# Four more quads of seven products in a decoder layer's projections, set in adjoining pairs

## The chip, the cores and the metric

The kernel runs on one core of a Trainium2 chip. The metric is the time of one execution in device microseconds (us); the number given for a kernel is the median of its runs. The engines are called PE (matrix products), PEld (its weight loads), DVE (vector), ACT (scalar), POOL and SP (which only issues transfers here). A window or a start time counts from the first instruction of the profiled execution.

## What is computed

One decoder layer over 256 tokens of width 2048, in float32. An input projection `h @ w_in` gives the queries, keys and values of three parallel token mixers (differential attention, retention, attention into a memory) and their gates. Each mixer's output goes through a projection of its own, is multiplied by a sigmoid gate, and the three are summed; then an output projection with a residual, and a gated feed-forward with a residual.

```python
h = rms_norm(x, attn_norm_g)
da_q, da_k, da_v, r_q, r_k, r_v, r_g, m_q, gates = split(h @ w_in)
o_da, o_ret, o_mem = diff_attention(...), retention(...), memory_attention(...)
g_da, g_ret, g_mem = split(gates)
merged = (sigmoid(g_da) * (o_da @ w_o_da) + sigmoid(g_ret) * (o_ret @ w_o_ret)
          + sigmoid(g_mem) * (o_mem @ w_o_mem))
x = x + merged @ w_out
hf = rms_norm(x, ffn_norm_g)
x = x + (silu(hf @ w_ffn_gate) * (hf @ w_ffn_up)) @ w_ffn_down
```

## The kernel before

All large products are made to near-float32 precision out of three passes: each operand is split into a rounded part and a rest (`w_hi`, `w_lo` for a weight, `hT_hi`, `hT_lo` for an activation), and hi\*hi, hi\*lo and lo\*hi are accumulated in PSUM. One pass is one matmul of 128x128 against 128x512.

**Quads.** Weights arrive in pairs: one transfer of 512 KB brings two blocks of 128x512 into `raw`, a ring of four pairs (`RING = 4`). A *quad* is two pairs, the same 256 rows of the weight for two neighbouring groups of 512 columns. Both of them serve two blocks of 128 tokens, so a quad is a 2x2 by 2x2 product of blocks. A plain quad ("n") makes it with eight block products, 24 matmuls. A fast quad ("S") makes it with seven, as in Strassen's method (Winograd's form), 21 matmuls. For that it needs combinations of the activations, which are made once ahead of the stage (`p_cmb_hi`, `r_cmb_hi` and their rests, for the quads of rows 4 to 7), and four sums of its weight blocks, which are made for each quad.

**What the engines do for a pair or a quad.** For a pair of a plain quad ACT copies `raw` to `w_hi` (line 546) and DVE subtracts to get `w_lo` (line 992). For a fast quad DVE first makes the four sums (lines 1183, 1185, 1186 in the projection; 1392 to 1395 in retention's branch; 1484 to 1487 in the output projection), then `w_lo` of the first pair (992) and of one half of the second (998); ACT meanwhile rounds the four sums (`p_hi`, line 697; `r_hi`), and DVE subtracts these for the rest of the sums (line 1190; 1399; 1491). The sums have two buffers, used in turn. PE starts a fast quad when both pairs' `w_lo` are there, makes three products from them (nine matmuls), then waits for the rest of the sums (`block_sum_lo`), and makes four products from these (twelve matmuls).

**How far ahead.** ACT and DVE go through the pairs in the order of use. In the step of pair x they prepare pair x+4: ACT's copy waits until PE has used pair x (`pair_used`), and the transfer of a pair into `raw` waits until DVE has split the pair four before it (`lo_done`), in SP's queue.

**Units.** The last part of the input projection consists of four units of eight quads, numbered 0 to 3 here (`PJ_KIND`, `PJ_K`; two groups of 512 columns each, positions 0 to 7). Retention's branch has two units (`RB_KIND`, `RB_K`), in each of them eight quads of its gate and then eight pairs of `w_o_ret`. `PJ_K` and `RB_K` say which rows of the weight stand at each position; a fast one must be among 4 to 7. The output projection has two units of the same kind (`OUT_KIND = ('nnnnSnSn', 'nnnSnSSn')`), which stay.

**Between units.** When the last fast quad of a projection unit is done, ACT copies one PSUM bank (`project_first`, line 684) and DVE makes four additions (`project_products`, lines 1197 to 1200) in the step of pair 13, and in that of pair 15, when the unit's last product is done, two more (`project_added`, lines 1206 and 1209). All these stand in DVE's order between its work for the next unit's pairs: in front of the additions the splits of pairs 14 and 15 of this unit and of pair 0 of the next, between them those of pairs 1 and 2, behind them that of pair 3, then the sums of the first fast quad. ACT scales the unit before (`project_scaled`, line 691) in the step of pair 10 of units 1 to 3, in front of the copy of pair 14.

Of the kernel before, what the change touches and what calls it, by code (L numbers as in the profile page):

```python
# [64 lines left out]
ALIGN = 8  # L65
SUM_PART = (2, 4, 6, 9, 11, 13)
N0, S0W, S0T, S1W, S1T, S2W, S2T, N1, S3W, S3T, S4W, S4T, S5W, S5T, D0, D1, D2, D3 = range(PARTS)
RB_KIND = ("nnSnSnSn", "nSnSSnSn")
RB_K = ((0, 1, 4, 2, 5, 3, 6, 7), (0, 4, 1, 5, 6, 2, 7, 3))
RB_BLOCKS, RB_Q0 = (0, 3, 7), 4  # L70
G_PJ = G_PROJ + 32
PJ_KIND = ("nnSnSnSn", "nnSnSnSn", "nnSnSnSn", "nnSnSnSn")
PJ_K = ((0, 1, 4, 2, 5, 3, 6, 7), (0, 1, 4, 2, 5, 3, 6, 7), (0, 1, 4, 2, 5, 3, 6, 7), (0, 1, 4, 2, 5, 3, 6, 7))
PJ_BLOCKS = tuple("".join(PJ_KIND[:r]).count("S") for r in range(5))
PJ_UNITS = 4
HEAD_SLOTS = 7
# [19 lines left out]
def program(nc, x, mem, positions, w_in, da_q_norm_g, da_k_norm_g, da_lambda_q1, da_lambda_k1,  # L96
# [6 lines left out]
    with ExitStack() as ctx:  # L103
# [212 lines left out]
        def fast_index(r, pos):  # L316

            return RB_BLOCKS[r] + RB_KIND[r][:pos].count("S") if RB_KIND[r][pos] == "S" else None

        def branch_pair(y):  # L320

            r, n = divmod(y, 24)
            if y >= 48 or n >= 16 or RB_KIND[r][n // 2] == "n":
                return None, 0
# [17 lines left out]
        def project_index(r, pos):  # L342

            return PJ_BLOCKS[r] + PJ_KIND[r][:pos].count("S") if PJ_KIND[r][pos] == "S" else None

        def project_pair(y):

            r, n = divmod(y, 16)
            if y >= 16 * PJ_UNITS or PJ_KIND[r][n // 2] == "n":
                return None, 0  # L350
# [30 lines left out]
        def _(sp):  # L381
            def load(w, row0, col0, g, s):

                if not (isinstance(g, int) and g < RING):
                    sp.wait_ge(lo_done, g - RING + 1)
                sp.dma_start(raw[:, s % RING], tiles(w, row0, col0)).then_inc(loaded[s % RING], 16)
# [46 lines left out]
            for r in range(PJ_UNITS):  # L433
                for n in range(16):
                    load(w_in2, 2 * P * PJ_K[r][n // 2], (2 * r + n % 2 + 4) * NCOL, G_PJ + 16 * r + n, n)
            for gate, wo, g0 in ((GATE_MEM, w_o_mem, G_MB), (GATE_DA, w_o_da, G_DB)):
# [3 lines left out]
            for r in range(2):  # L440
                for n in range(16):
                    load(w_in2, 2 * P * RB_K[r][n // 2], GATE_RT + (2 * r + n % 2) * NCOL, G_RB + 24 * r + n, n)
                for c in range(2):
# [1282 lines left out]
        def _(pe):  # L1726
# [8 lines left out]
            def pair(g, s, hi, lo, k0, p, first, last, col=None):  # L1735

                pe.wait_ge(lo_done, g + 1)
                if col is not None:
                    pe.wait_ge(col_lo, col)
                for k in range(2):  # L1740
                    for t in range(TB):
                        e = three_passes(s, hi, lo, k0, p, k, t, first, last)
                return e
# [83 lines left out]
            def project_plain(r, pos):  # L1827
                for h in range(2):
# [3 lines left out]
                    if pos == 0 and r > 0:  # L1832
                        pe.wait_ge(block_u, r)
                    pair(g, g, hT_hi, hT_lo, 2 * PJ_K[r][pos], 2 * (r % 2) + h, pos == 0, pos == 7).then_inc(pair_used, 1)

            def project_fast(r, pos):
                g, q, j = G_PJ + 16 * r + 2 * pos, PJ_K[r][pos], project_index(r, pos)
                a, b, n, i = g % RING, (g + 1) % RING, j % 2, q - 4
                first, last = j == PJ_BLOCKS[r], j == PJ_BLOCKS[r + 1] - 1
                (c0, c1), (d0, d1, d2, d3) = p_direct[r], p_temps[r]  # L1840
                if first and r == 0:
                    pe.wait_ge(M["lo"], MEM_H)
                    pe.wait_ge(p_split, 8)
                if first and r > 0:
                    pe.wait_ge(p_added, 2 * r)

                def combined(c):
                    return p_cmb_hi[:, i, c, :], p_cmb_lo[:, i, c, :]

                pe.wait_ge(lo_done, g + 2)  # L1850
                product(d0, *block_a(0, 2 * q), w_hi[:, a, 0, :], w_lo[:, a, 0, :], first, last)
                product(c0[:, 0, :], *block_a(0, 2 * q + 1), w_hi[:, a, 1, :], w_lo[:, a, 1, :], False, False
                        ).then_inc(pair_used, 1)
                product(c1[:, 0, :], *combined(2), w_hi[:, b, 1, :], w_lo[:, b, 1, :], False, False
                        ).then_inc(pair_used, 1)
                pe.wait_ge(block_sum_lo, j + 1)
                for c, (dst, act_blocks) in enumerate(((d2, combined(0)), (d3, combined(3)), (d1, combined(1)))):
                    product(dst, *act_blocks, p_hi[n][:, c, :], p_rest[n][:, c, :], first, last)
                product(c0[:, 1, :], *block_a(1, 2 * q + 1), p_hi[n][:, 3, :], p_rest[n][:, 3, :], False, False
                        ).then_inc(block_used, 1)  # L1860

            for r in range(PJ_UNITS):
                for pos in range(8):
                    (project_fast if PJ_KIND[r][pos] == "S" else project_plain)(r, pos)

# [95 lines left out]
            def branch_plain(r, pos):  # L1961
                for h in range(2):
                    g = G_RB + 24 * r + 2 * pos + h
                    if pos == 0:
                        pe.wait_ge(acc_free[h], U_RB + r + 1)
                    pair(g, g, hT_hi, hT_lo, 2 * RB_K[r][pos], h, pos == 0, pos == 7).then_inc(pair_used, 1)

            def branch_fast(r, pos):
                g, q, j = G_RB + 24 * r + 2 * pos, RB_K[r][pos], fast_index(r, pos)
                a, b, n, i = g % RING, (g + 1) % RING, j % 2, q - RB_Q0  # L1970
                first, last = j == RB_BLOCKS[r], j == RB_BLOCKS[r + 1] - 1
                if first:
                    pe.wait_ge(R["lo"], 4)
                    pe.wait_ge(merged, 4 + 2 * r)
                    pe.wait_ge(r_split, 8)

                def combined(c):
                    return r_cmb_hi[:, i, c, :], r_cmb_lo[:, i, c, :]

                pe.wait_ge(lo_done, g + 2)  # L1980
                product(at[:, 0, :], *block_a(0, 2 * q), w_hi[:, a, 0, :], w_lo[:, a, 0, :], first, last)
                product(acc[0][:, 0, :], *block_a(0, 2 * q + 1), w_hi[:, a, 1, :], w_lo[:, a, 1, :], False, False
                        ).then_inc(pair_used, 1)
                product(acc[1][:, 0, :], *combined(2), w_hi[:, b, 1, :], w_lo[:, b, 1, :], False, False
                        ).then_inc(pair_used, 1)
                pe.wait_ge(block_sum_lo, PJ_BLOCKS[PJ_UNITS] + j + 1)
                for c, (dst, act_blocks) in enumerate(((at[:, 2, :], combined(0)), (at[:, 3, :], combined(3)),
                                                       (at[:, 1, :], combined(1)))):
                    product(dst, *act_blocks, r_hi[n][:, c, :], r_rest[n][:, c, :], first, last)
                product(acc[0][:, 1, :], *block_a(1, 2 * q + 1), r_hi[n][:, 3, :], r_rest[n][:, 3, :], False, False  # L1990
                        ).then_inc(block_used, 1)


            for r in range(2):
                for pos in range(8):
                    (branch_fast if RB_KIND[r][pos] == "S" else branch_plain)(r, pos)
                for n in range(8):
# [233 lines left out]
```

## Time and profile before

| | |
|---|---|
| median of 3 runs | 1619.21 us (1618.89 to 1619.67) |
| the profiled execution | 1619.2 us, of which 1617.4 us span from the first to the last instruction |
| PE busy | 1610.5 us, 7340 matmuls |
| DVE busy | 1341.4 us (83% of the span) |
| ACT busy | 925.5 us (57%) |

Busy time of PE counts matmuls with their modelled ends, which overlap; the distance from start to start is what one costs in a row of them. Busy shares are averages over the span; the stages of the change have shares of their own.

### The profile page before, as it was taken

How to read it: one execution, taken by the hardware profiler on the slowest of the kernel's cores; microseconds unless marked ns; L12 is line 12 of the kernel's file. 1: busy time of each engine (PE TensorE's matmuls, PEld its weight loads, DVE VectorE, ACT ScalarE, POOL GpSimd, SP SyncE). 2: the span in 40 equal slices, each digit the busy share in tenths (PEclk: the TensorE clock that was granted, in tenths of full speed). 3: DMA queues.
4: the chain of work that ended last, by engine and by line, in shares of the span. 5: the costliest groups of instructions: out<-in, count | busy, mean ns of one | idle time of the engine just before them, and what ended most of it. 6: DMA issues, size and time to landing. Idle time of an engine off the chain costs nothing.

```text
span 1617.4 us, 19749 instructions
## 1 busy us (share of the span) xinstructions
PE 1610.5 (100%) x7340; PEld 1332.8 (82%) x7340; DVE 1341.4 (83%) x1399; ACT 925.5 (57%) x1001; POOL 82.2 (5%) x73
## 2 busy tenths in 40 slices
PE   9999999999999999999999999999999999999999
PEld 7888888888888888888888888888888888888887
DVE  5565658988677677777989999999999999999995
ACT  6654555555555544445555665665656655656653
POOL 0000000000011100000000000100100100100101
PEclk9999999999999999999999999999999999999999
DMA  9876555666555555566667646878867868868866
GB/s 346 273 215 190 157 151 180 209 198 204 188 164 160 166 168 169 180 185 205 201 231 246 222 144 224 245 220 248 248 213 246 253 206 250 247 213 243 248 214 176
DMA packets 178013, 341.45 MB, mean 211 GB/s; under 512 B 11792, under 2 KB 16400, under 8 KB 177168
## 3 DMA queue, kind: packets, MB, share of 16 engines
q1 hardware_dynamic: 167056, 319.45, 60.6%
q0 software_dynamic: 10880, 20.97, 7.1%
q8 instruction: 49, 0.80, 0.2%
q14 instruction: 28, 0.23, 0.0%
HBM read 317.31 MB, written 2.10 MB: 197 GB/s over the span
## 4 chain that ended last, share of the span: by engine, by line
PE 85%; issue 11%; DVE 1%; POOL 1%; DMA 0%; ACT 0%; DVEq 0%; ACTq 0%; SPq 0%; POOLq 0%
PE acc L1731 35%; PE at L1821 9%; PE at L1820 9%; PE at L1822 9%; PE acc L1820 5%; PE acc L1821 5%; PE acc L1822 5%; PE at L1731 4%; PE at L1753 2%; POOL rstd L519 1%; PE at L1800 0%; PE at L1783 0%; PE acc L1753 0%; DMA raw<-in_w_mem_kv 0%; DMA raw<-in_w_in 0%
## 5 line engine op out<-in xcount | busy, mean ns | idle before, releaser
L546 ACT ACTIVATE w_hi<-raw 128x1024 fp32r<-128x1024 f32 x308 | 325.1, 1059 | 316.5 <-PE acc L1731 232.9
L992 DVE TENSOR_TENSOR w_lo<-raw,w_hi 128x1024 fp32r<-128x1024 f32 x308 | 371.8, 1222 | 155.6 <-ACT w_hi L546 150.4
L1731 PE MATMUL acc<-w_hi,hT_hi 128*128 128x512 f32 x664 | 263.0, 396 | 0.0
L1731 PE MATMUL acc<-w_hi,hT_lo 128*128 128x512 f32 x664 | 258.8, 390 | 0.0
L1731 PE MATMUL acc<-w_lo,hT_hi 128*128 128x512 f32 x664 | 258.6, 389 | 0.0
L920 ACT ACTIVATE f_hi<-sum 128x2048 fp32r<-128x2048 f32 x60 | 115.3, 1921 | 122.0 <-DVE sum L1609 118.8
L1575 DVE TENSOR_TENSOR f_raw_rest<-f_raw,f_hi 128x2048 fp32r<-128x2048 f32 x64 | 145.2, 2284 | 4.0 <-ACT f_hi L910 4.0
L1731 PEld LDWEIGHTS acc<-w_hi,hT_hi 128*128 128x128 f32 x664 | 124.7, 188 | 27.7 <-issue 1.3
L1731 PEld LDWEIGHTS acc<-w_hi,hT_lo 128*128 128x128 f32 x664 | 124.6, 188 | 26.6
L1731 PEld LDWEIGHTS acc<-w_lo,hT_hi 128*128 128x128 f32 x664 | 124.8, 188 | 24.9
L1588 DVE TENSOR_TENSOR sum_rest<-sum,f_hi 128x2048 fp32r<-128x2048 f32 x60 | 137.2, 2287 | 3.9 <-ACT f_hi L920 3.9
L1820 PE MATMUL at<-f_hi,aT_hi 128*128 128x512 f32 x320 | 124.7, 390 | 0.0
L1822 PE MATMUL at<-f_hi,aT_lo 128*128 128x512 f32 x320 | 124.6, 389 | 0.0
L1821 PE MATMUL at<-f_raw_rest,aT_hi 128*128 128x512 f32 x320 | 124.5, 389 | 0.0
L1731 PE MATMUL acc<-w_hi,oT_hi 128*128 128x512 f32 x304 | 119.9, 394 | 1.2 <-DVE oT_lo L1018 1.2
L910 ACT ACTIVATE f_hi<-f_raw 128x2048 fp32r<-128x2048 f32 x64 | 119.8, 1904 | 0.2 <-DMA f_raw<-in_w_ffn_down 0.2
L1731 PE MATMUL acc<-w_hi,oT_lo 128*128 128x512 f32 x304 | 118.5, 390 | 0.0
L1731 PE MATMUL acc<-w_lo,oT_hi 128*128 128x512 f32 x304 | 118.3, 389 | 0.0
L1820 PE MATMUL acc<-f_hi,hT_hi 128*128 128x512 f32 x280 | 109.9, 392 | 0.0
L1822 PE MATMUL acc<-f_hi,hT_lo 128*128 128x512 f32 x280 | 109.0, 389 | 0.0
L1582 DVE TENSOR_TENSOR f_raw_rest<-f_raw,f_hi 128x1536 fp32r<-128x1536 f32 x60 | 105.2, 1753 | 0.7
L915 ACT ACTIVATE f_hi<-f_raw 128x1536 fp32r<-128x1536 f32 x60 | 88.9, 1481 | 11.7 <-PE acc L1822 9.4
(405 smaller groups left out, 3005.4 us busy)
## 6 DMA issues: line engine op xcount, KB each, us to landing
raw<-in_w_in SPq DMA_DIRECT2D x208, 512.0 KB, 3.9
f_raw<-in_w_ffn_down SPq DMA_DIRECT2D x88, 512.0 KB, 5.0
f_raw<-in_w_ffn_gate SPq DMA_DIRECT2D x80, 512.0 KB, 4.0
f_raw<-in_w_ffn_up SPq DMA_DIRECT2D x80, 512.0 KB, 5.2
proj<-down POOLq DMA_DIRECT2D x40, 512.0 KB, 6.5
raw<-in_w_mem_kv SPq DMA_DIRECT2D x32, 512.0 KB, 6.0
raw<-in_w_out SPq DMA_DIRECT2D x32, 512.0 KB, 4.7
raw<-in_w_o_mem SPq DMA_DIRECT2D x16, 512.0 KB, 5.1
```

The costliest lines, as they stand in the source:

```text
L546: act.activation(w_hi[:, s % RING], raw[:, s % RING], ACT.Copy).then_inc(hi_done, 1)
L910: act.activation(f_hi[slot(f, p)][:], f_raw[unit(f, u) % RAWS][:], ACT.Copy).then_inc(part_hi, 1)
L915: act.activation(f_hi[slot(f, p)][:, 0:3], f_raw[unit(f, u) % RAWS][:, 1:4], ACT.Copy).then_inc(part_hi, 1)
L920: act.activation(f_hi[slot(f, p)][:], sums[sum_buf(f, i)][:], ACT.Copy).then_inc(part_hi, 1)
L992: v.tensor_tensor(w_lo[:, s % RING], raw[:, s % RING], w_hi[:, s % RING].bitcast(F32), ALU.subtract).then_inc(lo_done, 1)
L1575: v.tensor_tensor(f_rest[r][:], f_raw[r][:], f_hi[slot(f, p)][:].bitcast(F32), ALU.subtract).then_inc(part_lo, 1)
L1582: v.tensor_tensor(f_rest[r][:, 1:4], f_raw[r][:, 1:4], f_hi[slot(f, p)][:, 0:3].bitcast(F32), ALU.subtract).then_inc(part_lo, 1)
L1588: v.tensor_tensor(sums_rest[n][:], sums[n][:], f_hi[slot(f, p)][:].bitcast(F32), ALU.subtract).then_inc(part_lo, 1)
L1731: e = pe.matmul(dst, a[:, k0 + k, tok], w[:, s % RING, k, :], start=first and k == 0 and n == 0, stop=last and k == 1 and n == 2)
L1820: pe.matmul(dst, hi, whi, start=first, stop=False)
L1821: pe.matmul(dst, hi, wlo, start=False, stop=False)
L1822: return pe.matmul(dst, lo, whi, start=False, stop=last)
```

## The change

The strings of kinds and the orders of rows are changed for three units of the projection and for one of retention's branch: a fourth quad becomes fast, and the four stand in two adjoining pairs (n n S S n S S n) where three stood apart from each other (n n S n S n S n). Unit 0 of the projection, unit 1 of the branch, and all functions stay as they are; the counts of fast quads, from which semaphore values are worked out, follow the strings.

```diff
-RB_KIND = ("nnSnSnSn", "nSnSSnSn")
-RB_K = ((0, 1, 4, 2, 5, 3, 6, 7), (0, 4, 1, 5, 6, 2, 7, 3))
-RB_BLOCKS, RB_Q0 = (0, 3, 7), 4
+RB_KIND = ("nnSSnSSn", "nSnSSnSn")
+RB_K = ((0, 1, 4, 5, 2, 6, 7, 3), (0, 4, 1, 5, 6, 2, 7, 3))
+RB_BLOCKS, RB_Q0 = (0, 4, 8), 4
 G_PJ = G_PROJ + 32
-PJ_KIND = ("nnSnSnSn", "nnSnSnSn", "nnSnSnSn", "nnSnSnSn")
-PJ_K = ((0, 1, 4, 2, 5, 3, 6, 7), (0, 1, 4, 2, 5, 3, 6, 7), (0, 1, 4, 2, 5, 3, 6, 7), (0, 1, 4, 2, 5, 3, 6, 7))
+PJ_KIND = ("nnSnSnSn", "nnSSnSSn", "nnSSnSSn", "nnSSnSSn")
+PJ_K = ((0, 1, 4, 2, 5, 3, 6, 7), (0, 1, 4, 5, 2, 6, 7, 3), (0, 1, 4, 5, 2, 6, 7, 3), (0, 1, 4, 5, 2, 6, 7, 3))
 PJ_BLOCKS = tuple("".join(PJ_KIND[:r]).count("S") for r in range(5))
```

## Rows read from the trace of the kernel before

**Rows 1.** The page: busy time by engine, PE's granted clock in 40 slices
```profile
PE 1610.5 (100%) x7340; PEld 1332.8 (82%) x7340; DVE 1341.4 (83%) x1399; ACT 925.5 (57%) x1001; POOL 82.2 (5%) x73
...
PEclk9999999999999999999999999999999999999999
```
**Rows 2.** The page: the chain that ended last, by engine
```profile
PE 85%; issue 11%; DVE 1%; POOL 1%; DMA 0%; ACT 0%; DVEq 0%; ACTq 0%; SPq 0%; POOLq 0%
```
**Rows 3.** Windows, one unit each: length, busy PE PEld DVE ACT POOL, clock, DMA
```profile
287.40:328.88 41.48, 41.48 (x184) 34.35 (x183) 36.80 (x35) 23.99 (x24) 0.00 (x0) 1.00 0.64 204
...
709.29:750.77 41.48, 41.48 (x184) 34.35 (x183) 36.57 (x34) 21.59 (x20) 0.00 (x0) 1.00 0.63 204
772.69:813.49 40.80, 40.80 (x182) 33.78 (x181) 38.58 (x36) 22.87 (x21) 0.00 (x0) 1.00 0.65 209
```
**Rows 4.** The chain in order of time (start, length): eight pairs of `w_o_ret`
```profile
750.93 21.76 PE at L1731 x96
```
**Rows 5.** Timeline of PE (start, length): first matmul of projection unit 1
```profile
287.40 0.39 PE L1731 MATMUL at<-w_hi,hT_hi 128*128 128x512 f32 x1
```
**Rows 6.** Timeline of DVE, unit 1: first fast quad, next pairs, next fast quad
```profile
292.27 1.22 DVE L1183 TENSOR_TENSOR p_sum<-raw 128x1024 f32<-128x1024 f32 x1
...
296.00 0.69 DVE L998 TENSOR_TENSOR w_lo<-raw,w_hi 128x512 fp32r<-128x512 f32 x1
296.93 2.29 DVE L1190 TENSOR_TENSOR p_sum<-p_sum,p_hi 128x2048 fp32r<-128x2048 f32 x1 [0.25 <-ACT p_hi L697]
299.14 2.35 DVE L992 TENSOR_TENSOR w_lo<-raw,w_hi 128x1024 fp32r<-128x1024 f32 x2
301.41 1.22 DVE L1183 TENSOR_TENSOR p_sum<-raw 128x1024 f32<-128x1024 f32 x1
```
**Rows 7.** Timeline of DVE, output projection, unit 1: S n S S
```profile
897.53 2.29 DVE L1491 TENSOR_TENSOR r_sum<-r_sum,r_hi 128x2048 fp32r<-128x2048 f32 x1
...
902.21 1.23 DVE L1484 TENSOR_TENSOR r_sum<-raw 128x1024 f32<-128x1024 f32 x1
...
913.74 2.29 DVE L1491 TENSOR_TENSOR r_sum<-r_sum,r_hi 128x2048 fp32r<-128x2048 f32 x1 [0.25 <-ACT r_hi L843]
```
**Rows 8.** Timeline of PE, the same adjoining pair
```profile
909.20 0.39 PE L1820 MATMUL acc<-w_hi,oT_hi 128*128 128x512 f32 x1
...
915.78 0.39 PE L1822 MATMUL at<-w_hi,hT_lo 128*128 128x512 f32 x1
916.09 0.50 PE L1820 MATMUL acc<-r_hi,hT_hi 128*128 128x512 f32 x1
916.42 0.40 PE L1821 MATMUL acc<-r_sum,hT_hi 128*128 128x512 f32 x1
```
**Rows 9.** Timeline of DVE, branch unit 1: S S n S
```profile
780.78 1.22 DVE L1392 TENSOR_TENSOR r_sum<-raw 128x1024 f32<-128x1024 f32 x1
...
792.30 2.29 DVE L1399 TENSOR_TENSOR r_sum<-r_sum,r_hi 128x2048 fp32r<-128x2048 f32 x1 [0.25 <-ACT r_hi L796]
...
797.07 1.23 DVE L1392 TENSOR_TENSOR r_sum<-raw 128x1024 f32<-128x1024 f32 x1 [0.21 <-DMA raw<-in_w_in]
```
**Rows 10.** Timeline of DVE from unit 1's last fast quad into unit 2
```profile
315.63 2.29 DVE L1190 TENSOR_TENSOR p_sum<-p_sum,p_hi 128x2048 fp32r<-128x2048 f32 x1 [0.24 <-ACT p_hi L697]
319.04 3.59 DVE L992 TENSOR_TENSOR w_lo<-raw,w_hi 128x1024 fp32r<-128x1024 f32 x3 [1.11 <-ACT w_hi L546]
324.28 0.69 DVE L1197 TENSOR_TENSOR proj<-acc,proj 128x512 f32<-128x512 f32 x1 [1.65 <-ACT proj L684]
...
333.20 1.22 DVE L1183 TENSOR_TENSOR p_sum<-raw 128x1024 f32<-128x1024 f32 x1
```
**Rows 11.** Timeline of ACT: the scaling in front of the copy of pair 14
```profile
315.51 2.55 ACT L691 ACTIVATE proj<-proj,row_rstd 128x512 f32<-128x512 f32 x4
```
**Rows 12.** Timeline of DVE, branch unit 0: sums of the first fast quad
```profile
713.53 1.22 DVE L1392 TENSOR_TENSOR r_sum<-raw 128x1024 f32<-128x1024 f32 x1
```
**Rows 13.** The page: transfers of the input projection's weights, median time to landing
```profile
raw<-in_w_in SPq DMA_DIRECT2D x208, 512.0 KB, 3.9
```

## The prediction

> **What bounds the kernel now.** I read the page first: PE is busy for 1610.5 of 1617.4 us, and its granted clock is full (2.4 GHz) in all 40 slices [rows 1]. The chain that ended last agrees: 85% of it is PE, and most of the rest is "issue", time in which the chain waits for nothing that the profile shows [rows 2]. So the time is the number of matmuls times what one costs, plus any hole in PE's stream. The windows of the units come next. Unit 1 of the projection takes 41.48 us with three fast quads, unit 0 of the branch the same, unit 1 of the branch 40.80 us with four [rows 3]. What one matmul costs is read from a run without a hole: 96 of them in 21.76 us, 0.2267 us each [rows 4]. A unit with three fast quads has 5 x 24 + 3 x 21 = 183 matmuls, 41.48 us; one with four has 180, 40.80 us. Both are just what the windows show, so no unit has a hole today, and every fast quad gives what it saves. The same windows show the next engine: DVE is busy for 36.80 of the 41.48 us [rows 3]. The question is therefore whether DVE can serve a fourth fast quad, and adjoining pairs, in time. For that I read DVE's timeline beside PE's.
>
> **What is removed.** Four plain quads become fast, 4 x 3 = 12 matmuls less: 12 x 0.2267 = 2.72 us off the path, 0.17% [rows 4]. One block product of each quad goes, no transfer is added or dropped, and the order of the rows moves none past another queue's work. The Trainium skill ("TensorE: Matmul & The Clock Gate", section Back-to-back issue gap) gives two other prices for 512 columns, 215.8 ns for an isolated matmul and 131 ns in a sustained stream. By these the twelve would be worth 2.59 or 1.57 us, an estimate from that page; the trace has 226.7 ns, and the trace decides.
>
> **What is added on DVE.** A fast quad from its first sum to the rest of its sums: 292.27 to 296.93 + 2.29 = 299.22, that is 6.95 us. The next quad's two splits follow and take 301.41 - 299.14 = 2.27 us, so the quad itself holds DVE for 301.41 - 292.27 - 2.27 = 6.87 us [rows 6]. A plain quad holds it for 2.27 us. One more fast quad is thus 4.60 us more DVE in a unit: 36.80 + 4.60 = 41.4 us of work against 40.8 us of PE [rows 3, 6]. That alone says that DVE, which has slack today, becomes the bound of units 1 to 3. ACT stands at 24 us a unit [rows 3] and is far from the bound.
>
> **The adjoining pair.** From the first sum of a pair's first quad to the rest of the sums of its second, DVE needs 6.87 + 6.95 = 13.82 us. Two pairs of the trace show this directly: 913.74 + 2.29 - 902.21 = 13.82 us in the output projection [rows 7], and 792.30 + 2.29 - 780.78 = 13.81 us in branch unit 1 [rows 9]. PE, from its first matmul of the first quad to the first that needs the second quad's sums, makes 21 + 9 = 30 matmuls, 6.80 us. So PE runs through only if DVE's sums begin 7.02 us before PE reaches the pair. In the output projection they begin 909.20 - 902.21 = 6.99 us ahead, and there PE does stop: the sums end at 916.03, the next matmul starts at 916.09 instead of 916.01, and the one behind it 0.33 us later instead of 0.23 [rows 7, 8]. So PE resumes 0.06 us after DVE, and a stop costs 0.10 us more on restart.
>
> **First pair of unit 1.** Unit 0 and what stands between it and unit 1 are unchanged, so the first sum stays at 292.27 [rows 6] and PE at 287.40 [rows 5]. PE now reaches the first fast quad after 48 matmuls and needs the second quad's sums after 78, at 287.40 + 17.68 = 305.08. They are there at 292.27 + 13.82 = 306.09, and PE resumes at 306.15: 1.07 us late.
>
> **Second pair of a unit.** Between the two pairs lies one plain quad. The output projection shows S n S S: from the rest of the first S (897.53 + 2.29 = 899.82) to that of the last (916.03) DVE takes 16.21 us [rows 7]. That is 2.39 us to the next sums and 13.82 us for the pair; of the 2.39, two splits are 2.27 (begun 0.09 us before the rest is complete) and some 0.2 us a late delivery, which branch unit 1 shows as 0.21 us after its pair [rows 9]. PE has in that stretch 12 + 24 + 21 + 9 = 66 matmuls, 14.96 us. If PE was held at the first pair, it is held again at the second, for 16.21 - 14.96 = 1.25 us. Without the late delivery it is 1.04 us.
>
> **From a unit into the next.** After the last rest of sums DVE now splits three pairs, adds, splits, adds and splits. Its first split waits 1.12 us (319.04 - 317.92) [rows 10] because ACT scales for 2.55 us in front of the copy of pair 14 [rows 11]; this order stays. Three splits at 1.14 us each are 3.42, and from the additions to the next sums it is 333.20 - 324.28 = 8.92 us [rows 10]. So the next sums begin 13.46 us after the last rest, and the next first pair is complete 13.46 + 13.82 = 27.28 us after it. PE makes 12 + 24 + 24 + 24 + 21 + 9 = 114 matmuls meanwhile, 25.84 us: held for 1.44 us. The lower bound takes DVE as never late for the additions. Today PE ends unit 1's last fast quad at 328.88 - 5.44 = 323.44 [rows 3], and the sums follow 9.76 us later [rows 10]; then the interval is 0.16 + 2.72 + 9.76 + 13.82 = 26.46 us and the loss 0.62 us. I take 1.44, as every link in it is a row.
>
> **The branch's unit 0.** PE starts at 709.29 [rows 3], the sums at 713.53 [rows 12]. Complete at 727.35, resumed at 727.41, needed at 726.97: 0.44 us, then 1.25 us at the second pair. Behind both chains of units a last restart costs 0.10 us.
>
> **Sum.** Holds: unit 1 1.07 + 1.25, units 2 and 3 each 1.44 + 1.25, then 0.10; branch 0.44 + 1.25 + 0.10: together 9.59 us. Less 2.72 us for the matmuls: +6.87 us. Against the profiled execution's 1619.2 us, which is the median of the runs too (1619.21), that is 1626.1 us. What follows these units hides nothing, as PE has no idle time there to give; nor is more lost there, as DVE's last additions come some 1 us late, while PE needs their results a plain quad later. With the lower bounds (0.62 at two transitions, 1.04 at four second pairs) the holds are 7.11 us, and the time 1623.6 us. If each of the eight pairs starts 0.3 us later than worked out here (0.21 us is the wait for a delivery that the rows show [rows 9]), that is 2.4 us more: 1628.5 us.
>
> **Rivals.** *The lead holds* (the other side): PE never waits, and the time is 1619.2 - 2.7 = 1616.5 us. For it: branch unit 1 has four fast quads, an adjoining pair among them, and no hole in 40.80 us [rows 3]. Against it: there PE reaches the pair after 69 matmuls, at 788.33, and the sums begin 7.55 us ahead of that [rows 3, 9]. It decides at a lead of 7.02 us; PE reaches the first pairs 10.88 us into a unit, and by the rows above the lead is 6.01 us in unit 1 and 6.64 us in the branch. *Only second pairs hold*: PE's holds give DVE the time back at the transition, so the first pairs come free; 4 x 1.25 + 0.4 - 2.7 = +2.7 us, 1621.9 us. For it: DVE idles 1.11 and 1.65 us at a transition today [rows 10]. Against it: the first pair of unit 1 is late by rows that nothing before it changes. *Deliveries fall behind*: `raw` comes free later when DVE is late, and a fast quad needs both of its transfers before the first sum. Behind a first pair the last slot comes free 6.87 + 4.42 us after the pair's first sum [rows 6], 4.7 us before the next sums are due, and a transfer takes 3.9 us at the median [rows 13]; were the second of two in a row to land 1.2 us later than that leaves, four pairs would lose 4.8 us more: 1631 us. Against it stand the two waits of 0.2 us [rows 7, 9].
>
> **How the numbers follow.** The chance of the sum as worked out is 0.66, with a range of its own of 1623.6 to 1628.5 us; second pairs alone 0.15; late deliveries 0.10; the lead holds 0.06; something else 0.03. I predict 1626.1 us. The range of 8 in 10 takes in the sum's own range and the second rival, 1621.0 to 1629.0 us, and leaves out the first rival and the late deliveries. About 0.2% (3.2 us) is what a measurement of this kernel can tell from no change. Faster by more needs more than all twelve matmuls give: 0.03. Within it lie the second rival and nearly all of the first: 0.20. Slower: 0.77.
>
> **What would show it.** In the profile after: 12 matmuls less; PE waiting for line 1190 at the second quad of each adjoining pair, about 1.1 us first and 1.2 us second in unit 1, about 1.4 and 1.2 us in units 2 and 3, and for line 1399 0.4 and 1.2 us in the branch; units 1 to 3 some 43 us long, the branch's 42.5 us; DVE without idle time of more than 0.3 us in units 2 and 3, but for the wait behind ACT's scaling. The prediction is wrong if PE's stream stays closed at the first pairs, if the additions at a transition start as soon after PE's last fast quad as today, if sums wait for transfers by 1 us, or if the granted clock falls behind a hold, which no row of this trace shows.

## The result, and the profile after

The changed kernel takes 1628.83 us (median of 6 runs, 1627.53 to 1630.55), the kernel before 1619.44 us beside it (6 runs, 1618.80 to 1620.93). The ratio is 1.0056, with an interval of 1.0046 to 1.0067: slower, by 9.4 us between the medians. The profiled execution of after is the fastest of its six, 1627.53 us with a span of 1625.6 us; against the span before, 1617.4 us, that is 8.2 us.

The page of after, busy time by engine and the chain that ended last by engine:

```profile
PE 1613.6 (99%) x7328; PEld 1329.6 (82%) x7328; DVE 1358.2 (84%) x1415; ACT 929.8 (57%) x1005; POOL 82.1 (5%) x73
...
PE 82%; DVE 11%; ACT 3%; issue 2%; DMA 1%; SPq 0%; DVEq 0%; ACTq 0%
```

PE makes twelve matmuls less than before [rows 1]. The chain now runs through DVE and ACT for 14% of the span, where DVE and ACT had about 1% [rows 2]. The places are in the windows, from PE's first matmul of a unit to that of the next (columns as in [rows 3]): units 1, 2 and 3 of the projection, two microseconds inside unit 1, the branch's unit 0, and unit 1 of the output projection.

```profile
287.49:331.68 44.19, 42.12 (x182) 33.42 (x180) 40.17 (x38) 24.99 (x25) 0.00 (x0) 1.00 0.59 190
331.68:374.91 43.23, 41.99 (x181) 33.48 (x180) 40.69 (x39) 25.08 (x25) 0.00 (x0) 1.00 0.60 195
374.91:418.16 43.25, 41.99 (x182) 33.48 (x180) 40.27 (x39) 25.10 (x25) 0.00 (x0) 1.00 0.60 195
...
302.00:304.00 2.00, 1.60 (x7) 1.05 (x6) 1.75 (x3) 2.00 (x2) 0.00 (x0) 1.00 0.00 0
...
715.73:758.03 42.30, 41.73 (x181) 33.55 (x180) 40.39 (x38) 22.76 (x21) 0.00 (x0) 1.00 0.59 191
888.44:932.59 44.15, 43.90 (x200) 35.90 (x199) 40.48 (x44) 26.62 (x36) 0.00 (x0) 1.00 0.70 236
```

Each changed unit took 41.48 us before, with PE busy throughout [rows 3]. Now they take 44.19, 43.23, 43.25 and 42.30 us: 7.05 us more in sum, although each has three matmuls less. PE is idle 1.2 to 2.1 us in each projection unit. That is less than a unit's holds cost, because at a stop the matmuls on both sides are no longer overlapped: they count 0.39 and 0.50 us, where the stream brings one every 0.227 us. DVE is busy for 40.2 to 40.7 us of 42 to 44, and the granted clock stays at full speed (2.4 GHz). The rest of the 8.2 us of span lies in units that the change doesn't touch: +0.27 us in the branch's unit 1 (40.80 to 41.07), +0.63 us in the output projection's unit 1 (43.52 to 44.15), and about 0.2 us at the start and behind the projection.

PE's waits in after (engine, destination and line, whom it waited for; us in total, times, longest). Before has none of these; its two waits, for other lines, are in after too:

```profile
PE acc L1820 <- DVE w_lo L998: 2.5, 4, 1.3
...
PE at L1820 <- DVE w_lo L998: 1.0, 3, 0.6
...
PE acc L1820 <- DVE p_sum L1190: 0.8, 4, 0.2
PE at L1820 <- DVE p_sum L1190: 0.4, 2, 0.2
PE at L1820 <- DVE r_sum L1399: 0.4, 2, 0.2
```

In seven of the eight held quads PE is stopped twice: at the first matmul for the half pair of line 998, and nine matmuls later for the rest of the sums (line 1190 or 1399). The second stop is short only because the first has already absorbed the delay. Both come from one engine: line 998 is DVE's work right ahead of the sums' rest. The timeline of PE (start, length, [idle before <- whom]) gives the moments at which it resumes:

```profile
306.23 0.50 PE L1820 MATMUL acc<-p_hi,p_cmb_hi 128*128 128x512 f32 x1 [0.20 <-DVE p_sum L1190]
...
320.81 0.50 PE L1820 MATMUL acc<-w_hi,hT_hi 128*128 128x512 f32 x1 [1.29 <-DVE w_lo L998]
323.34 0.50 PE L1820 MATMUL acc<-p_hi,p_cmb_hi 128*128 128x512 f32 x1 [0.18 <-DVE p_sum L1190]
...
350.60 0.50 PE L1820 MATMUL at<-p_hi,p_cmb_hi 128*128 128x512 f32 x1 [0.20 <-DVE p_sum L1190]
...
366.60 0.50 PE L1820 MATMUL at<-p_hi,p_cmb_hi 128*128 128x512 f32 x1 [0.21 <-DVE p_sum L1190]
...
733.73 0.50 PE L1820 MATMUL at<-r_hi,r_cmb 128*128 128x512 f32 x1 [0.16 <-DVE r_sum L1399]
...
749.73 0.50 PE L1820 MATMUL at<-r_hi,r_cmb 128*128 128x512 f32 x1 [0.21 <-DVE r_sum L1399]
```

And DVE's timeline in units 1 to 3:

```profile
302.95 0.68 DVE L998 TENSOR_TENSOR w_lo<-raw,w_hi 128x512 fp32r<-128x512 f32 x1
...
309.47 1.23 DVE L1183 TENSOR_TENSOR p_sum<-raw 128x1024 f32<-128x1024 f32 x1 [1.02 <-DMA raw<-in_w_in]
...
336.73 1.22 DVE L1183 TENSOR_TENSOR p_sum<-raw 128x1024 f32<-128x1024 f32 x1
...
348.25 2.29 DVE L1190 TENSOR_TENSOR p_sum<-p_sum,p_hi 128x2048 fp32r<-128x2048 f32 x1 [0.25 <-ACT p_hi L697]
...
364.25 2.29 DVE L1190 TENSOR_TENSOR p_sum<-p_sum,p_hi 128x2048 fp32r<-128x2048 f32 x1 [0.25 <-ACT p_hi L697]
...
367.65 3.50 DVE L992 TENSOR_TENSOR w_lo<-raw,w_hi 128x1024 fp32r<-128x1024 f32 x3 [1.10 <-ACT w_hi L546]
...
379.98 1.22 DVE L1183 TENSOR_TENSOR p_sum<-raw 128x1024 f32<-128x1024 f32 x1
```

The pair of unit 2 takes DVE 348.25 + 2.29 - 336.73 = 13.81 us, as both pairs of before [rows 7, 9]. At both pairs of unit 2 PE follows 0.06 us behind DVE: the sums are complete at 350.54 and 366.54, PE resumes at 350.60 and 366.60. Unit 1 has one thing more: its second pair's sums waited 1.02 us for a transfer.

DVE is not busy all the time. From the first sums of unit 2 to those of unit 3 it takes 43.25 us and is busy for 40.48 of them:

```profile
336.73:379.98 43.25, 42.01 (x182) 33.49 (x181) 40.48 (x39) 25.08 (x25) 0.00 (x0) 1.00 0.60 195
```

Of the 2.77 us left, 2.1 are waits for ACT: four times 0.25 us for the rounded sums, and 1.10 us behind the scaling (two of the four, and the 1.10, stand in the lines above). So DVE's busy time alone would fit into PE's 40.80 us; DVE's chain, its work together with these waits, does not.

### The profile page after: what moved, and what is told of

Same layout as the page of the kernel before. It is cut to its first block, busy times and chain, and to the rows that moved or that the text cites. A ratio compares the mean times of both kernels' runs of the same rounds, so it can differ in the third digit from the quotient of the medians.

```text
span 1625.6 us, 19749 instructions
## 1 busy us (share of the span) xinstructions
PE 1613.6 (99%) x7328; PEld 1329.6 (82%) x7328; DVE 1358.2 (84%) x1415; ACT 929.8 (57%) x1005; POOL 82.1 (5%) x73
## 4 chain that ended last, share of the span: by engine, by line
PE 82%; DVE 11%; ACT 3%; issue 2%; DMA 1%; SPq 0%; DVEq 0%; ACTq 0%
PE acc L1731 34%; PE at L1820 9%; PE at L1821 9%; PE at L1822 9%; PE acc L1820 5%; PE acc L1822 5%; PE acc L1821 5%; PE at L1731 3%; DVE w_lo L992 3%; PE at L1753 2%; ACT p_hi L697 1%; DVE p_sum L1183 1%; DVE p_sum L1190 1%; DMA raw<-in_w_out 1%; DVE p_sum L1185 1%
## 5 line engine op out<-in xcount | busy, mean ns | idle before, releaser
L546 ACT ACTIVATE w_hi<-raw 128x1024 fp32r<-128x1024 f32 x304 | 319.5, 1058 | 300.5 <-PE acc L1731 218.3
L992 DVE TENSOR_TENSOR w_lo<-raw,w_hi 128x1024 fp32r<-128x1024 f32 x304 | 366.8, 1222 | 148.3 <-ACT w_hi L546 144.2
L1731 PE MATMUL acc<-w_hi,hT_hi 128*128 128x512 f32 x648 | 256.6, 396 | 0.1
L1731 PE MATMUL acc<-w_hi,hT_lo 128*128 128x512 f32 x648 | 252.5, 390 | 0.0
L1731 PE MATMUL acc<-w_lo,hT_hi 128*128 128x512 f32 x648 | 252.4, 389 | 0.0
```

Of the source, the lines that this page charges most:

```text
L546: act.activation(w_hi[:, s % RING], raw[:, s % RING], ACT.Copy).then_inc(hi_done, 1)
L992: v.tensor_tensor(w_lo[:, s % RING], raw[:, s % RING], w_hi[:, s % RING].bitcast(F32), ALU.subtract).then_inc(lo_done, 1)
L1731: e = pe.matmul(dst, a[:, k0 + k, tok], w[:, s % RING, k, :], start=first and k == 0 and n == 0, stop=last and k == 1 and n == 2)
```

## The experiments

Each edit is a change to after unless it says otherwise. "Lengths" are units 1, 2, 3 and the branch's unit 0, in us. The diffs show the lines that matter: the orders of rows follow the kinds, and the branch, where it is named, is changed likewise.

**The kernel after once more, unaltered**, to see which parts of the trace repeat.

> The changed kernel once more, unaltered. Theory 1 (PE is held because DVE's work between two rests of sums is longer than PE's matmuls there): the same holds, about 1.3 us at the first and 1.0 us at the second pair of units 2 and 3, whose lengths stay 43.2 us within 0.2; the 2.0 us at unit 1's second pair, of which 1.0 us was a late transfer, and the 0.6 us in the output projection may come out between 0.2 and 1.3 us, as transfers vary. Median 1627.5 to 1630 us. Rival (a late transfer is a fixed part of the change): the waits for a transfer stand at the same quads with the same lengths.

Measured: 1627.28 us against 1618.79, ratio 1.0054 (1.0038 to 1.0071). Lengths 44.01, 43.27, 43.24, 42.31, in sum 6.91 us over before. The holds repeat, the late transfer in unit 1 with them; the output projection's unit does not (43.66 instead of 44.15 us).

**The same quads without two adjoining pairs in units 1 to 3.** Four fast quads stay, one adjoining pair instead of two.

```diff
-PJ_KIND = ("nnSnSnSn", "nnSSnSSn", "nnSSnSSn", "nnSSnSSn")
+PJ_KIND = ("nnSnSnSn", "nSnSSnSn", "nSnSSnSn", "nSnSSnSn")
```

> Four fast quads in each of the projection's units 1 to 3 in the order n S n S S n S n, with one adjoining pair, which DVE can begin over 7.0 us ahead; the branch as in the changed kernel. Theory 1 (DVE's work per unit decides): units 2 and 3 stay at 43 to 44 us, time 1625 to 1630 us, and the holds move to the quad at position 1, which comes right behind the additions. Rival (adjoining pairs decide): the one pair has lead enough, the units take 40.8 us, and the time is 1618.5 us, 1.1 us of the branch's lengthening included.

Measured: 1626.63 us, ratio 1.0051 (1.0034 to 1.0068). Lengths 43.76, 43.91, 43.22, 42.30. The windows of units 2 and 3:

```profile
330.95:374.86 43.91, 41.78 (x182) 33.48 (x180) 40.81 (x39) 25.09 (x25) 0.00 (x0) 1.00 0.59 192
374.86:418.08 43.22, 41.76 (x181) 33.48 (x180) 39.78 (x38) 25.09 (x25) 0.00 (x0) 1.00 0.58 191
```

This is the order of the branch's unit 1, which ran without a hole in before [rows 3]. Here the loss stays nearly whole. The two adjoining pairs are therefore not the cause; the loss goes with the fourth fast quad, and so with what DVE's chain has to do in a unit.

**Three fast quads, the pair early or late.** Both are changes to the kernel before; they keep its three fast quads, and have one adjoining pair, in units 1 to 3 and the branch's unit 0 (`RB_KIND` likewise).

```diff
-PJ_KIND = ("nnSnSnSn", "nnSSnSSn", "nnSSnSSn", "nnSSnSSn")
+PJ_KIND = ("nnSnSnSn", "nnSSnSnn", "nnSSnSnn", "nnSSnSnn")   # early
+PJ_KIND = ("nnSnSnSn", "nnnSSnSn", "nnnSSnSn", "nnnSSnSn")   # late
```

> Three fast quads per changed unit, as before, but two of them adjoining and early: n n S S n S n n, in units 1 to 3 of the projection and unit 0 of the branch. Theory 1 (lead): unit 1 is held 1.2 us (lead 6.0 us of 7.0), the branch 0.5 us, units 2 and 3 hardly (0 to 0.2 us each), as the additions come earlier in these: 1621 to 1622 us. Rival (an adjoining pair costs by itself what it cost in the changed kernel, some 1.2 us each): 1624 to 1625 us.

> Three fast quads per changed unit, two of them adjoining but later: n n n S S n S n. Theory 1 (lead): DVE has 11 us of lead at each pair, no hold over 0.3 us anywhere, units of 41.5 us: 1619 to 1620 us. Rival (an adjoining pair costs by itself): 1624 us.

Measured: early 1621.35 us, ratio 1.0018 (1.0009 to 1.0028), lengths 42.80, 41.71, 41.88, 42.05. Late 1619.09 us, ratio 1.0002 (0.9993 to 1.0012), all four 41.48. Windows of the early one's units 1 and 2 and branch unit 0, then of the late one's unit 1:

```profile
287.12:329.92 42.80, 42.23 (x184) 34.12 (x183) 37.55 (x35) 23.59 (x24) 0.00 (x0) 1.00 0.61 199
329.92:371.63 41.71, 41.71 (x185) 34.27 (x183) 36.49 (x34) 23.76 (x24) 0.00 (x0) 1.00 0.62 203
...
710.62:752.67 42.05, 41.84 (x184) 34.20 (x183) 35.34 (x34) 21.36 (x20) 0.00 (x0) 1.00 0.59 200
```

```profile
287.20:328.68 41.48, 41.48 (x184) 34.36 (x183) 36.80 (x35) 23.73 (x24) 0.00 (x0) 1.00 0.62 203
```

One plain quad more in front of the pair, and the adjoining pair costs nothing: the lead decides, as the prediction had it, with 6.01 us in unit 1 of the early one too little. (How near to 7.02 us the limit lies, these two don't show.) With the pair early, the first unit pays 1.3 us and the following ones 0.2 to 0.4, since three fast quads leave DVE time to catch up.

**DVE's added work alone.** To the kernel before, with its three fast quads and no adjoining pair, unused additions of 128x1024 are added on DVE in units 1 to 3: two behind the fourth pair of a unit, or two there and two behind the eighth. Their results are read by nothing.

```diff
+                if x >= 16 and x % 16 in (3, 7):        # (3,) for two
+                    for dst in (pm_flat[:, 0:1024], sq_flat[:, 0:1024]):
+                        v.tensor_tensor(dst, proj[:, 0, 0:1024], proj[:, 1, 0:1024], ALU.add)
```

> The kernel before with two additions of 128x1024 on DVE put into each of the projection's units 1 to 3, in the step of pair 3; their results are not used. 2.28 us more on DVE a unit, nothing else. Theory 1 (a unit is as long as PE's matmuls or DVE's chain, whichever is longer): DVE's chain comes to about 40.9 us a unit, under PE's 41.48, so the units stay at 41.5 us but for a hold of up to 0.3 us in unit 1, where the second fast quad's rest of sums has 2.2 us to spare: 1619.5 to 1620 us. Rival (any work added to DVE in these units is lost to PE): 2.3 us more in each unit, 1626 us.

> The kernel before with four such additions in each of units 1 to 3, two in the step of pair 3 and two in that of pair 7: 4.56 us more on DVE a unit, which is what one more fast quad costs it, with no fourth fast quad, no adjoining pair and no change of transfers. Theory 1: DVE's chain comes to 43.1 to 43.3 us; units 2 and 3 take that, as in the changed kernel, unit 1 takes 42.8 to 43 us, and the time is 1624 to 1625 us. Rival (the holds need adjoining pairs): the units stay within 0.5 us of 41.48 us and the time under 1621 us.

Measured: two 1619.48 us, ratio 0.9998 (0.9988 to 1.0007), units 41.84, 41.48, 41.48. Four 1624.97 us, ratio 1.0034 (1.0020 to 1.0047). The four's windows of units 1 to 3:

```profile
287.25:330.23 42.98, 42.39 (x184) 34.11 (x183) 40.30 (x38) 23.72 (x24) 0.00 (x0) 1.00 0.61 195
330.23:373.62 43.39, 42.59 (x184) 34.03 (x183) 41.06 (x39) 23.72 (x24) 0.00 (x0) 1.00 0.62 195
373.62:416.83 43.21, 42.38 (x184) 34.03 (x183) 40.55 (x39) 23.72 (x24) 0.00 (x0) 1.00 0.62 194
```

Units of 183 matmuls become as long as those of after with 180, with the same DVE work and no fast quad more. Two additions fit into DVE's slack; four do not. This is the plainest proof that the cause is on DVE. Here too DVE's busy time in units 2 and 3, 41.06 and 40.55 us, is below PE's 41.48: it is the chain with its waits that is too long.

**The link through ACT at a transition.** The scaling of line 691, in front of which DVE's splits queue, is moved from the unit's eleventh pair to its fourth.

```diff
-                if x >= 16 and x % 16 == 10:
+                if x >= 16 and x % 16 == 3:
```

> The changed kernel with ACT's scaling of the unit before moved from the step of pair 10 to that of pair 3, where ACT waits for DVE anyway. Theory 1 (the chain on DVE sets the units' length, and its wait of 1.11 us at the transition is a link of it): units 2 and 3 become 1.0 to 1.1 us shorter each, 42.1 us, and the time falls by 2.0 to 2.3 us. Rival (the first pairs are held by the additions or by transfers, the wait behind the scaling is slack): the lengths stay within 0.3 us.

Measured: 1626.74 us against 1619.85, ratio 1.0039 (1.0025 to 1.0053). Lengths 44.39, 42.48, 42.48, 42.30. Unit 2's window, and DVE at its end:

```profile
331.90:374.38 42.48, 41.82 (x182) 33.47 (x181) 40.71 (x39) 25.09 (x25) 0.00 (x0) 1.00 0.61 198
```

```profile
365.95 3.49 DVE L992 TENSOR_TENSOR w_lo<-raw,w_hi 128x1024 fp32r<-128x1024 f32 x3
...
369.76 0.69 DVE L1197 TENSOR_TENSOR proj<-at,proj 128x512 f32<-128x512 f32 x1 [0.33 <-ACT proj L684]
```

The wait of 1.10 us before the splits is gone, and units 2 and 3 are 0.75 us shorter; I had expected 1.0 to 1.1. The additions now wait 0.33 us for ACT's copy of PE's result, which is the next link. 1.42 us of hold less 0.75 is 0.67 us, close to the 0.62 that the prediction had as its lower bound for just this link.

**The rounding in two halves as well.** ACT rounds two of a quad's four sums as soon as these two are there, in the projection and in the branch, besides the earlier scaling.

```diff
+                act.wait_ge(block_sum_b, j + 1)
+                act.activation(p_hi[j % 2][:, 0:2], p_sum[j % 2][:, 0:2], ACT.Copy)
                 act.wait_ge(block_sum_done, j + 1)
-                act.activation(p_hi[j % 2], p_sum[j % 2], ACT.Copy).then_inc(block_sum_hi, 1)
+                act.activation(p_hi[j % 2][:, 2:4], p_sum[j % 2][:, 2:4], ACT.Copy).then_inc(block_sum_hi, 1)
```

> The kernel scale_early, and ACT's rounding of the four sums in two instructions, the first of which starts when two of the sums are made; this takes away DVE's wait of 0.25 us in front of each rest of sums. Theory 1: four quads a unit give 1.0 us, so units 2 and 3 come to 41.1 to 41.3 us, the branch's unit 0 and unit 1 gain 0.5 to 1.0 us as well, and the time is 1620 to 1622 us: near the kernel before, not below it by more than 1 us. Rival (DVE's waits are not on the path): no more than 0.5 us against scale_early.

Measured: 1621.37 us, ratio 1.0011 (1.0001 to 1.0020). Lengths 43.07, 41.40, 41.37, 41.14; units 1 and 2:

```profile
287.17:330.24 43.07, 41.77 (x181) 33.44 (x180) 40.02 (x39) 25.44 (x29) 0.00 (x0) 1.00 0.61 195
330.24:371.64 41.40, 41.33 (x181) 33.62 (x180) 40.53 (x39) 25.53 (x29) 0.00 (x0) 1.00 0.63 204
```

In units 2 and 3 and the branch the holds of a unit come down to 0.3 to 0.6 us together (over 40.80); unit 1 keeps its late transfer. DVE is as busy as in after, 40.53 us, but now of 41.40: with the same work, the waits for ACT made 1.8 us of a unit. There is hardly more to be had from order.

**Half of the rests.** DVE makes the rest of two of the four sums only, and PE uses these two twice; the right rests of the other two are left out, so the output of these units lacks them.

```diff
-                v.tensor_tensor(p_rest[j % 2], p_sum[j % 2], p_hi[j % 2].bitcast(F32),
+                v.tensor_tensor(p_rest[j % 2][:, 0:2], p_sum[j % 2][:, 0:2], p_hi[j % 2][:, 0:2].bitcast(F32),
```

> The changed kernel with DVE subtracting the rests of two of the four sums only, in projection and branch; PE uses these two twice, so two block products of a fast quad lack the right rest, and PE's work is unchanged. It takes 1.07 us a fast quad off DVE. Theory 1: four quads take 4.3 us off DVE's 43.2 us a unit, a pair's chain falls from 13.8 to 11.7 us, and all holds in the four units go: 40.8 us each and 1616.5 to 1617.5 us in all, the 2.7 us of the twelve matmuls below the kernel before. Rival (PE is held by the splits of the second pair's weights or by transfers, which this leaves in place): at least 3 us of holds stay, 1619.5 us or more.

Measured: 1618.44 us, ratio 0.9993 (0.9984 to 1.0003), above the 1616.5 to 1617.5 that I expected. Lengths 41.70, 41.10, 41.34, 40.80. Unit 1 and the branch, and DVE's sums in units 1 and 2:

```profile
288.78:330.48 41.70, 41.21 (x181) 33.63 (x180) 34.95 (x38) 24.85 (x25) 0.00 (x0) 1.00 0.62 198
...
710.46:751.26 40.80, 40.80 (x181) 33.78 (x180) 36.54 (x38) 22.87 (x21) 0.00 (x0) 1.00 0.65 207
```

```profile
309.76 1.23 DVE L1183 TENSOR_TENSOR p_sum<-raw 128x1024 f32<-128x1024 f32 x1 [2.69 <-DMA raw<-in_w_in]
...
350.77 1.23 DVE L1183 TENSOR_TENSOR p_sum<-raw 128x1024 f32<-128x1024 f32 x1 [0.87 <-DMA raw<-in_w_in]
```

In the branch the unit falls to 40.80 us, the full worth of the fourth fast quad. In the projection 0.9, 0.3 and 0.5 us over 40.80 stay. There the sums of all three second pairs wait for transfers, so a second limit stands right behind the first; in unit 1 PE's one stop, at the second pair, follows such a wait:

```profile
320.03 0.50 PE L1820 MATMUL acc<-w_hi,hT_hi 128*128 128x512 f32 x1 [0.49 <-DVE w_lo L998]
```

Not all of the rest is late transfers, as unit 2's small stop (346.21) comes ahead of its late sums.

**Other rows in unit 1**, to see whether the late transfer belongs to what is fetched or to the place.

```diff
-PJ_K = ((0, 1, 4, 2, 5, 3, 6, 7), (0, 1, 4, 5, 2, 6, 7, 3), ...
+PJ_K = ((0, 1, 4, 2, 5, 3, 6, 7), (0, 1, 6, 7, 3, 4, 5, 2), ...
```

> The changed kernel with the two pairs' rows of weights exchanged in the projection's unit 1 (rows 6, 7 first and 4, 5 second; plain quads of rows 3 and 2 exchanged too). Asked: does the transfer that lands 1.0 us late in front of unit 1's second pair belong to these rows? If so, unit 1 takes 43.1 us instead of 44.0 to 44.4. If it belongs to the place in the unit, unit 1 stays at 44.0 to 44.4 us. Units 2 and 3 43.2 us either way.

Measured: 1627.40 us against 1619.69, ratio 1.0045 (1.0029 to 1.0060). Lengths 44.42, 43.70, 43.24, 42.33; the sums of unit 1's second pair begin at 309.69 and waited 1.27 us for their transfer:

```profile
309.69 1.23 DVE L1183 TENSOR_TENSOR p_sum<-raw 128x1024 f32<-128x1024 f32 x1 [1.27 <-DMA raw<-in_w_in]
```

With other rows the late transfer stays, so it belongs to the place and not to these rows. Unit 2, whose rows are as in after, came to 43.70 us and not to 43.2: its second pair's sums waited 0.34 us for a transfer as well.

**A version of both**: the earlier scaling and the split rounding, four fast quads in units 2 and 3 and the branch, but three as before in unit 1.

```diff
-PJ_KIND = ("nnSnSnSn", "nnSSnSSn", "nnSSnSSn", "nnSSnSSn")
+PJ_KIND = ("nnSnSnSn", "nnSnSnSn", "nnSSnSSn", "nnSSnSSn")
```

> What the runs so far point to: ACT's scaling in the step of pair 3 and its rounding of the sums in two instructions, unit 1 of the projection with three fast quads as before, units 2 and 3 and the branch's unit 0 with four. Theory 1: unit 1 41.48 us, units 2 and 3 41.0 to 41.4, the branch 41.1: 0.5 to 1.2 us less than the kernel before, 1618.3 to 1619 us, less than a measurement of this kernel can tell from no change. Rival (four fast quads a unit always cost): 1620 us or more.

Measured: 1619.63 us, ratio 1.0000 (0.9991 to 1.0009). Lengths 41.48, 41.25, 41.27, 41.06: 0.86 us less in sum, too little to be seen in the time, which is above the 1618.3 to 1619 us that I expected. No version that was run beats the kernel before.

**The kernel before once more**, beside these.

> The kernel before once more, unaltered, for how far its transfers vary. Theory 1 and the rival alike: 1619 to 1621 us, units of 41.48 us without a hold; the stop at the adjoining pair of the output projection, 0.19 us in the first trace, may lie between 0 and 0.8 us.

Measured: 1619.47 us, ratio 0.9998 (0.9988 to 1.0008), all four lengths 41.48.

## Why the prediction was right, and where it was not

**The matmuls.** 7340 became 7328, as said. The price held too: where no hold was left, in the branch of the half-rests kernel, three matmuls less took 41.48 to 40.80 us, 0.227 us each. The two prices of the Trainium skill ("TensorE: Matmul & The Clock Gate", section Back-to-back issue gap), 215.8 and 131 ns, would have made this 0.65 or 0.39 us, an estimate from that page; the measured 0.68 us decides for the row.

**The bound.** DVE became the bound of units 1 to 3, as forecast: four unused additions in the kernel before do the same, and another order of the four fast quads hardly changes it. But the sum of 41.4 us against 40.8 does not show it. It adds 4.60 us for which a quad holds DVE, a wait of 0.25 us among them, to 36.80 us for which DVE is busy. Busy time came to 40.69 and 40.27 us in units 2 and 3, less than PE's 40.80. What exceeds it is the chain with its waits for ACT, 43.25 us, and taking these waits away with the same work brought a unit to 41.40 us. So that step had the right sign by luck, and ACT, called far from the bound at 24 us a unit, sets links of the chain. The holds below were worked out along the chain, and there the mechanism was right.

**The holds**, worked out from the resumed and the needed times as the prediction did:

| hold | predicted | measured | from |
|---|---|---|---|
| unit 1, first pair | 1.07 | 1.06 | 306.23 - (287.49 + 17.68) |
| unit 1, second pair | 1.25 | 2.15 | 323.34 - 306.23 - 14.96 |
| unit 1 to 2 | 1.44 | 1.42 | 350.60 - 323.34 - 25.84 |
| unit 2, second pair | 1.25 | 1.04 | 366.60 - 350.60 - 14.96 |
| branch, first pair | 0.44 | 0.32 | 733.73 - (715.73 + 17.68) |
| branch, second pair | 1.25 | 1.04 | 749.73 - 733.73 - 14.96 |

Unit 3 repeats unit 2 (1.41 and 1.05 us). The four units grew by 7.05 us where the sum said 6.87. The value taken for a transition was the right one of its two ends, and its mechanism too: DVE's 13.46 us from the last rest to the next sums are 379.98 - 366.54 = 13.44 in after, and taking ACT's scaling away left about the lower end.

**What missed: the term of the late delivery.** The prediction put some 0.2 us of it into every second pair. It was nothing in three of them, which held PE for the 1.04 us that the working has "without the late delivery", and 1.0 us at one. The two errors nearly cancel in the sum: 3 x 0.21 too much, 0.9 too little. That the sum came out so near is luck in this part. So the rival of late deliveries was real at one pair out of the four, and with DVE relieved it comes forward in the projection. Sums that wait 1 us for a transfer were also among the prediction's own signs of being wrong, and at this pair the sign came true.

**What missed: "nor is more lost there".** The branch's unit 1 lost 0.27 us and the output projection's unit 1 0.63 us, at sums that waited for their transfers. DVE's last additions, said to come some 1 us late, are 0.8 us late behind the projection (419.58 - 418.16 against 412.50 - 411.84), and little is lost there. In the branch they are not late: they begin 0.20 us behind the end of its unit 0 in both kernels (750.97 and 758.23). What had not been counted in the branch's unit 1 are the transfers: sums that waited 0.36 us (788.48) made the adjoining pair late. It goes with the change: in the five kernels with the holds of after in the branch that unit takes 40.83 to 41.07 us, in the nine other profiles 40.80. The second is less clear. The six kernels with four fast quads in units 1 to 3 and all rests made take 43.66 to 44.46 us in the output projection's unit 1, the eight other profiles 43.25 to 43.79, before 43.52 and 43.63. That points to the change; by what path it would come was not tested.

**What missed in the signs**: most of PE's waiting is named line 998, not 1190. The sums still set when PE goes on, but PE's first stop is one step earlier in the quad.

**The size.** 1626.1 us was forecast, 1628.83 measured: in the range, 0.2 us under its upper end, and above the likeliest case's own 1628.5. Of the 2.7 us, 0.2 are in the four units, about 1.1 in the unchanged parts of the profiled execution, 0.1 around its span, and 1.3 lie between that execution and the median of the six runs. The two other rivals fell: PE's stream did not stay closed, and the first pairs did not come free.

## What to carry to other kernels

When a cheaper algorithm for the busy engine moves work to a helper, follow the helper's chain once around a steady unit, its work and the waits that come back in each, and compare that with the new, shorter length of the unit: 43.25 us against 40.80 here, where busy time alone, 40.48 us, would have fitted. Here the waits could be removed, which was worth 1.8 us a unit; the other order of the fast quads was worth next to nothing. Then find the lead that the helper needs at each place; with three fast quads, a pair that cost over 1 us at one place cost nothing one quad later. Work set close together also leaves the transfers behind it less time (4.7 us here), so look at these next.

## What the hardware showed unexpectedly

**An adjoining pair empties the transfer queue.** From 302 to 304 us in unit 1 nothing is moved at all (the window above, last two columns: 0.00, 0 GB/s): all four slots of the ring wait for DVE. The two next transfers then start 0.6 us apart (303.07 and 303.67). The chain that ended last shows what the second took in unit 1 of after (start, length):

```profile
303.67 5.68 DMA raw<-in_w_in
...
309.47 1.24 DVE p_sum L1183
```

In unit 2 the last slot came free at 348.00, and the sums at 352.73 waited for nothing; there the transfers had at most 4.7 us. In the middle of unit 1's two, an instruction load of 16 KB occupies a DMA engine. The transfers by queue in 306.5 to 307.0 us (packets, MB, share of 16 engines' time):

```profile
q1 hardware_dynamic: 96, 0.20, 100.8%
q8 instruction: 1, 0.02, 12.5%
```

12.5% of 16 engines over 0.5 us is 1.0 us of one engine, about as much as the delivery is late. In the stages of the change such loads come every 23 to 33 us. One starts 2.7 to 3.3 us ahead of the late sums in all seven kernels in which sums of unit 1 are late by more than 0.8 us (after, its repeat, the swapped rows, the early pair, the early scaling, the split rounding and the half rests). In units 2 and 3 of after they fall at 335, 367.5 and 396 us, outside such a stretch. Both late sums of units 2 and 3 with the quads spread, at 342.49 and 402.50, have one 2.7 and 3.3 us ahead as well, and so have the late sums of after behind the changed units (788.48, 873.06 and 899.81, by 2.5, 2.7 and 3.9 us).

The fourteen profiles together say the same of the transfers themselves. From 286 to 420 and from 706 to 815 us, 225 transfers of this weight into `raw` start 0.6 to 0.8 us behind another one. For 35 of them a load starts while they are under way or at most 0.5 us ahead, and 20 of these took over 5.2 us to landing; of the 190 others 2 did, and their median is 4.45 us. That would explain why only unit 1 is hit and why other rows don't help. It is still a coincidence in time and not a test: no run moved such a load alone. Nor has every wait one so near ahead: with half of the rests 0.87 us at 350.77, where DVE comes sooner and the transfer took a usual 4.46 us, and 1.22 us at 797.27; in before 1.15 us at 891.63 in the output projection.

**The start differs between executions.** In the profiles of half rests and of the mixed version the granted clock is at its lower level (1.2 GHz) from about 9 to 12 us, and the first unit begins at 247.10 and 246.83 us instead of 245.72. PE was busy for 2.56 us from 4 to 8 us there (half rests), and for 3.06 us in before, whose clock stayed at 2.4 GHz. The part of the 9.4 us that no profile here shows may be of this kind; that stays open.
